# Six PSUM banks for the first turned tiles, and the dt product in full precision behind the sixth block

## What was changed

The ring of turned banks starts with 8 halves (four tiles) that go to banks 5, 6, 7, 2, 3, 4 and again 5, 6; one semaphore counts their reads in order. ScalarE and VectorE take tile 4's square and normalisation ahead of tile 3's copies, and the halving of the taps stands ahead of tile 4's normalisation. The dt weights are padded to 32 columns by the host and loaded ahead of x tile 4; they are used as they are, in f32, so the rounding and the subtraction that made their two halves go. The dt product is no longer four pieces behind blocks 0, 2, 4 and 5 in two banks, but two parts (u_hi, then u_lo) behind blocks 5 and 6; each multiplies all four banks of slots, and each bank of slots has 32 of the 128 output columns. The step sizes, their sums and the cumulated sums follow one block later.

```diff
-DT_AT = (0, 2, 4, 5)
-SIZES_AT = 6
-SUMS_AT = 10
-CUM_AT = 11
+DT_AT = (5, 6)
+SIZES_AT = 7
+SUMS_AT = 11
+CUM_AT = 12
+EARLY_BANKS, EARLY = (5, 6, 7, 2, 3, 4), 8
...
     def use(self, key):
-        return self.at[key] // 2
+        return (self.at[key] - EARLY) // 2
     def in_bank(self, key):
+        if self.at[key] < EARLY:
+            return EARLY_BANKS[self.at[key] % len(EARLY_BANKS)]
         return 3 if not self.bank(key) else 4 if self.at[key] < self.moved else 2
...
-        dt_raw = rows("dt_raw", [P, KT, SSM_HEADS])
-        dt_w = rows("dt_w", [P, KT, 2 * SSM_HEADS], F32R)
+        dt_w = rows("dt_w", [P, KT, 2 * SSM_HEADS])
...
-        dt_ps = [ps[0:2 * SSM_HEADS, 6 + r, :] for r in range(2)]
+        dt_ps = ps[:, 6, :]
...
                 load_w(1)
+                sp.dma_start(dt_w[:, :, :], w_dt).then_inc(dt_in, 16)
+                sp.dma_start(table[:, :], table_in_).then_inc(table_in, 16)
                 load_x(4)
-                sp.dma_start(table[:, :], table_in_).then_inc(table_in, 16)
-                sp.dma_start(dt_raw[:, :, :], w_dt).then_inc(dt_in, 16)
...
                 normalise(3)
                 u_low(2)
+                dve.wait_ge(table_in, 16)
+                dve.tensor_scalar(taps, taps, 0.5, None, ALU.mult).then_inc(taps_halved, 1)
+                dve.wait_ge(taps_halved, 1)
+                normalise(4)
                 u_low(3)
-                normalise(4)
                 normalise(5)
...
-                            dve.wait_ge(dt_hi_made, 1)
-                            dve.tensor_tensor(dt_w[:, :, SSM_HEADS:2 * SSM_HEADS], dt_raw[:, :, :],
-                                              dt_w[:, :, 0:SSM_HEADS].bitcast(F32), ALU.subtract).then_inc(dt_lo_made, 1)
...
                 u_high(2)
                 high(1)
+                square(4)
                 u_high(3)
-                square(4)
                 square(5)
                 for kind, n in STREAM[4:]:
                     if kind == "u":
                         u_high(n)
-                        for i in [6] if n == 4 else [7, 8] if n == 5 else [n + SQUARED_AHEAD]:
+                        for i in [n + 2] if n < 7 else [9, 10] if n == 7 else [n + SQUARED_AHEAD]:
                             if i < TT:
                                 square(i)
-                        if n == 4:
-                            act.wait_ge(dt_in, 16)
-                            act.activation(dt_w[:, :, 0:SSM_HEADS], dt_raw[:, :, :], ACT.Copy).then_inc(dt_hi_made, 1)
...
                 def wait_bank(key):
+                    at = RING.at[key]
+                    if at < EARLY + 2:
+                        seen = at - len(EARLY_BANKS) + 1 if at < EARLY else EARLY_BANKS.index(RING.in_bank(key)) + 1
+                        if seen > 0:
+                            pe.wait_ge(early_read, seen)
+                        return
                     if RING.use(key):
                         pe.wait_ge(turn_read[RING.bank(key)], RING.use(key))
...
-                def dt_products(tb):
-                    if tb == 0:
-                        pe.wait_ge(dt_lo_made, 1)
-                    if tb >= 2:
-                        pe.wait_ge(dt_kept, tb - 1)
-                    for half in range(2):
-                        wait_read(pe, ("turn_u", 4 * tb + 3, half))
+                def dt_products(part):
+                    if part == 0:
+                        pe.wait_ge(dt_in, 16)
+                        for half in range(2):
+                            wait_read(pe, ("turn_u", TT - 1, half))
                     for kk in range(KT):
-                        hi, lo = (slots_of(u[:, kk, :], tb * BANK, BANK, 1) for u in (u_hi, u_lo))
-                        pe.matmul(dt_ps[tb % 2], dt_w[:, kk, :], hi, start=(kk == 0), stop=False)
-                        last = pe.matmul(dt_ps[tb % 2], dt_w[:, kk, :], lo, start=False, stop=(kk == KT - 1))
-                    last.then_inc(dt_part, 1)
+                        for tb in range(TB):
+                            seen = slots_of((u_lo_f32 if part else u_hi_f32)[:, kk, :], tb * BANK, BANK, 1)
+                            last = pe.matmul(dt_ps[tb * 2 * SSM_HEADS:(tb + 1) * 2 * SSM_HEADS, :], dt_w[:, kk, :], seen,
+                                             start=(part == kk == 0), stop=(part == 1 and kk == KT - 1))
+                    if part:
+                        last.then_inc(dt_part, 1)
```

More of the change, by code:

```diff
@@ L397, in build @@
         u_lo = u("u_lo", [P, KT, SLOTS], F32R)
+        u_hi_f32, u_lo_f32 = (u_part[:, :, :].bitcast(F32) for u_part in (u_hi, u_lo))
         w = Rooms(nc, U_END, W_END)
@@ L507, in build @@
         turned = sem("turned")
-        turn_read = [sem(f"turn_read{b}") for b in range(2)]
+        early_read, turn_read = sem("early_read"), [sem(f"turn_read{b}") for b in range(2)]
         w_in_sem = [sem(f"w_in{r}") for r in range(LOW_RING)]
@@ L513, in build @@
             sem(n) for n in ("haloed", "first_tapped", "tapped", "tanh_made", "item_done"))
-        dt_hi_made, dt_lo_made, dt_part, dt_kept, dt_done, dt_step, dt_shaped = (
-            sem(n) for n in ("dt_hi_made", "dt_lo_made", "dt_part", "dt_kept", "dt_done", "dt_step", "dt_shaped"))
+        dt_part, dt_kept, dt_done, dt_step, dt_shaped = (
+            sem(n) for n in ("dt_part", "dt_kept", "dt_done", "dt_step", "dt_shaped"))
         sums_done, reach_made, sized, late_step = (sem(n) for n in ("sums_done", "reach_made", "sized", "late_step"))
@@ L595, in wait_read @@
         def wait_read(eng, key):
+            if RING.at[key] < EARLY:
+                eng.wait_ge(early_read, RING.at[key] + 1)
+                return
             eng.wait_ge(turn_read[RING.bank(key)], RING.use(key) + 1)
@@ L912, in u_low @@
                                           ALU.subtract)\
-                            .then_inc(turn_read[RING.bank(key)], 1)
+                            .then_inc(early_read if RING.at[key] < EARLY else turn_read[RING.bank(key)], 1)
                 def taps_of(b):
@@ L1026, in step_ratio @@
                     op(dve.tensor_tensor(by_bank(dt_a), seen_dt[:, :, :, 0:SSM_HEADS], by_bank(wide(bias_row)), ALU.add))
-                    op(dve.tensor_tensor(by_bank(dt_a), by_bank(dt_a), seen_dt[:, :, :, SSM_HEADS:2 * SSM_HEADS], ALU.add))
                     op(dve.scalar_tensor_tensor(out=dt_b, in0=dt_a, scalar=-1.0, in1=dt_a, op0=ALU.mult, op1=ALU.max))
@@ L1350, in keep_state, with keep_dt @@
                         act.activation(state_t[:, :], ps_state, ACT.Copy).then_inc(state_kept, 1)
-                def keep_dt(tb):
-                    act.wait_ge(dt_part, tb + 1)
-                    act.activation(pairs(dt_fm[tb * 2 * SSM_HEADS:(tb + 1) * 2 * SSM_HEADS, :]), in_order(dt_ps[tb % 2]), ACT.Copy).then_inc(dt_kept, 1)
+                def keep_dt():
+                    act.wait_ge(dt_part, 1)
+                    act.activation(pairs(dt_fm[:, :]), in_order(dt_ps), ACT.Copy).then_inc(dt_kept, 1)
                 def dt_shape():
@@ L1444, in behind @@
                         act.activation(cum_fm[:, :], spread_ps[0:2 * SSM_HEADS, 0:LOC], ACT.Copy).then_inc(cum_kept, 1)
-                    if n - 1 in DT_AT[:-1]:
-                        keep_dt(DT_AT.index(n - 1))
                     if n == DT_AT[-1]:
-                        keep_dt(TB - 1)
+                        keep_dt()
                 def take_k(j, tb):
@@ L1687, in states @@
                                 wait_read(pe, key)
-                            pe.wait_ge(dt_kept, TB)
+                            pe.wait_ge(dt_kept, 1)
                         else:
@@ L1696, in states @@
                     last.then_inc(stated, 1)
-                def dt_products(tb):
-                    if tb == 0:
-                        pe.wait_ge(dt_lo_made, 1)
-                    if tb >= 2:
-                        pe.wait_ge(dt_kept, tb - 1)
-                    for half in range(2):
-                        wait_read(pe, ("turn_u", 4 * tb + 3, half))
-                    for kk in range(KT):
-                        hi, lo = (slots_of(u[:, kk, :], tb * BANK, BANK, 1) for u in (u_hi, u_lo))
-                        pe.matmul(dt_ps[tb % 2], dt_w[:, kk, :], hi, start=(kk == 0), stop=False)
-                        last = pe.matmul(dt_ps[tb % 2], dt_w[:, kk, :], lo, start=False, stop=(kk == KT - 1))
-                    last.then_inc(dt_part, 1)
+                def dt_products(part):
[3 more added lines that the diff above has]
+                            wait_read(pe, ("turn_u", TT - 1, half))
+                    for kk in range(KT):
+                        for tb in range(TB):
[4 more added lines that the diff above has]
+                        last.then_inc(dt_part, 1)
                 def turn_dt():
-                    pe.wait_ge(dt_kept, TB)
+                    pe.wait_ge(dt_kept, 1)
                     for j in range(BANK // P):
@@ L1802, in score @@
                         pe.wait_ge(y_made, X_TILES)
```

(4 more changed lines are left out.)

## The computation

```python
u = rms_norm(hid, norm_pre_w)
proj = einsum('bsd,de->bse', u, w_in)            # every mixer reads this
q, k, v, g_attn, z, xbc, dt_raw = split(proj)    # dt_raw: 16 columns, one for each SSM head
xbc = silu(causal_depthwise_conv(xbc, conv_w, conv_b))
dt = softplus(dt_raw + dt_bias)                  # the step sizes of the scan
y = ssd_chunked(xs, dt, a, b_mat, c_mat) + d_skip * xs
...                                              # gating, attention, output projection, norm, residual
```

## The kernel as it stood

| | before |
|---|---|
| time, median of 3 runs | 808.83 us (807.92 to 830.01) |
| time of the profiled execution | 809.04 us |
| span in the profile, slowest core | 807.1 us (cores 803.9 to 807.1) |
| PE busy | 781.1 us, 97% of the span |
| PEld busy | 658.7 us, 82% |
| DVE busy | 405.6 us, 50% |
| ACT busy | 353.7 us, 44% |
| chain that ended last | 86% PE, 3% DVE, 1% ACT |

### Profiler output for the unedited kernel

The page is one execution under the profiler, slowest core; times in us unless marked ns, Lnnn a source line. Parts: engine busy times, 40 slices in busy tenths (PEclk is TensorE's granted clock), DMA queues, the critical chain, the costliest instruction groups (busy, mean ns, idle before and its releaser), DMA issues.

```text
span 807.1 us, 11833 instructions; the slowest of 8 cores (803.9 to 807.1 us)
## 1 busy us (share of the span) xinstructions
PE 781.1 (97%) x4666; PEld 658.7 (82%) x4666; DVE 405.6 (50%) x741; ACT 353.7 (44%) x703; POOL 179.5 (22%) x139
## 2 busy tenths in 40 slices
PE   6789999999999999999999999999999999999997
PEld 4567787888888888888888888888888888888885
DVE  5567586657656565566351341525233241524554
ACT  5566453356455453563433341524333242424542
POOL 4322051303113123031322223212222222021001
PEclk9899999999999999999999999999999999999999
DMA  8340020101101001011221111110111111014911
GB/s 248 123 128 4 2 78 27 53 2 52 53 1 53 27 28 53 1 52 53 73 78 53 53 54 53 52 30 26 56 48 53 53 53 53 27 53 120 313 64 52
DMA packets 17944, 49.51 MB, mean 61 GB/s; under 512 B 1633, under 2 KB 5857, under 8 KB 17890
## 3 DMA queue, kind: packets, MB, share of 16 engines
q1 hardware_dynamic: 17618, 47.72, 19.5%
q0 software_dynamic: 272, 1.05, 0.4%
HBM read 46.66 MB, written 1.05 MB: 59 GB/s over the span
## 4 chain that ended last, share of the span: by engine, by line
PE 86%; DVE 3%; ACT 1%; issue 1%; DVEq 0%; POOLq 0%; ACTq 0%; POOL 0%
PE ps L1656 20%; PE ps L1658 20%; PE ps L1657 20%; PE ps L1847 3%; PE ps L1818 3%; PE ps L1694 3%; PE ps L1875 2%; PE ps L1677 2%; PE ps L1903 2%; PE ps L1904 2%; PE ps L1905 2%; PE ps L1836 2%; PE ps L1768 1%; DVE conv_out L926 1%; PE ps L1770 1%
## 5 line engine op out<-in xcount | busy, mean ns | idle before, releaser
L1656 PE MATMUL ps<-u_hi,w_hi 128*128 128x512 f32 (+3 forms) x944 | 341.7, 362 | 0.0
L1658 PE MATMUL ps<-u_hi,w_lo 128*128 128x512 f32 (+3 forms) x944 | 331.6, 351 | 0.0
L1657 PE MATMUL ps<-u_lo,w_hi 128*128 128x512 f32 (+3 forms) x944 | 331.1, 351 | 0.0
L790 POOL TENSOR_TENSOR w_lo<-w_raw,w_hi 128x1024 fp32r<-128x1024 f32 x52 | 128.3, 2467 | 493.9 <-ACT w_hi L1278 493.9
L1658 PEld LDWEIGHTS ps<-u_hi,w_lo 128*128 128x128 f32 x944 | 178.7, 189 | 22.5
L1656 PEld LDWEIGHTS ps<-u_hi,w_hi 128*128 128x128 f32 x944 | 179.4, 190 | 21.1 <-issue 0.5
L1657 PEld LDWEIGHTS ps<-u_lo,w_hi 128*128 128x128 f32 x944 | 179.3, 190 | 20.0
L926 DVE SCALAR_TENSOR_TENSOR conv_out<-conv_in,table,conv_out 128x512 f32<-128x512 f32 (+1 forms) x132 | 115.9, 878 | 14.3 <-ACT conv_out L1319 11.0
L1331 ACT ACTIVATE tanh<-conv_out 128x512 f32<-128x512 f32 (+1 forms) x44 | 26.4, 601 | 94.0 <-DVE conv_out L926 94.0
L1169 DVE TENSOR_TENSOR keys_lo<-ps,keys_hi 128x256 fp32r<-128x256 f32 (+2 forms) x40 | 15.9, 434 | 91.6 <-ACT keys_hi L1460 91.6
L1278 ACT ACTIVATE w_hi<-w_raw 128x1024 fp32r<-128x1024 f32 x52 | 54.5, 1047 | 3.0 <-PE ps L1658 3.0
(11 more groups left out here) (198 smaller groups left out, 927.2 us busy)
## 6 DMA issues: line engine op xcount, KB each, us to landing
w_raw<-in_w_in SPq DMA_DIRECT2D x52, 512.0 KB, 3.5
late<-in_w_out SPq DMA_DIRECT2D x16, 512.0 KB, 9.9
x_tok<-in_x SPq DMA_DIRECT2D x14, 512.0 KB, 5.3
x_tok_last<-in_x SPq DMA_DIRECT2D x2, 512.0 KB, 8.3
late<-y POOLq DMA_DIRECT2D x1, 1024.0 KB, 5.7
x_res<-in_x SPq DMA_DIRECT2D x1, 1024.0 KB, 12.2
out<-o_tok SPq DMA_DIRECT2D x4, 256.0 KB, 2.1
masks<-in_masks SPq DMA_DIRECT2D x1, 896.0 KB, 4.6
```

The lines of the kernel that those rows point to most:

```text
L790: pool.tensor_tensor(w_lo[t % LOW_RING][:, :, :], w_raw[t % LOW_RING][:, :, :], w_hi[t % HIGH_RING][:, :, :].bitcast(F32), ALU.subtract).t ...
L1656: pe.matmul(dst, hi[:, kk, :], u_of[kk], start=(kk == 0), stop=False)
L1657: pe.matmul(dst, hi[:, kk, :], u_of[KT + kk], start=False, stop=False)
L1658: last = pe.matmul(dst, lo[:, kk, :], u_of[kk], start=False, stop=(kk == KT - 1))
```

## A guess before measuring

TensorE, busy for 97% of the span, was taken to bound the kernel. The terms -22 + 14 + 3 - 1 gave about -6 us, so 803 us was predicted, range 797 to 813 us.

## Timing with the edit

The edit cost 0.68% of the run time.

| | before | after |
|---|---|---|
| median | 808.89 us | 814.16 us |
| ratio of after to before | | 1.0068, 95% interval 1.0053 to 1.0083 |
| span in the profile, slowest core | 807.1 us | 812.1 us |
| PE busy | 781.1 us | 783.1 us |

What follows compares the result with a forecast made beforehand.

Steps and rivals of the forecast that it cites:

- old dt and its wait: Woven front: PE's 4.44 us wait for low dt weights and the four old dt products leave, about 22 us less.
- new dt: 64 full-precision matmuls come in; if four quarters overlap as two halves do, they take about 14 us.
- given back in the front: Woven stretches: VectorE already busy 8.3 to 8.6 of 10 us, so without dt fillers PE meets its pace; 3 us lost.
- six banks: At the start: save perhaps 1 us, since high and low weights and the arrival of x come last anyhow.
- overlap of the quarters: New dt product: four column quarters overlap as two halves did, so 64 matmuls take about 14 us, not some 56.
- risk named as the strongest: New dt product: quarters overlap only two at a time, dt 28 us, time about 817 us (one at a time, 845).

## Afterwards

### Why the prediction was wrong

The prediction was 803 us, from the sum of -22 us (old dt and its wait), +14 us (new dt), +3 us (given back in the front) and -1 us (six banks). The kernel took 814.16 us against 808.89 us.

**The main cause of the loss is a term that the sum put at nothing, without a reason: what dt feeds was moved behind a wait of ScalarE, which cost 6.5 us.** The change puts the step sizes behind block 7 instead of block 6. There ScalarE's first work is to round the next weight tile, which must wait until TensorE has finished block 7. In the changed kernel ScalarE sat for 5.62 us in that wait while dt had been turned at 100.3 us; the tanh of block 6, for which VectorE stood still for 9.44 us, and the shaping of dt followed, and the copy that empties the projection bank of block 7 came at 112.72 us. TensorE, which by then multiplies blocks of only 260 columns, ran out of free banks and waited 1.9 and 2.7 us, and after that second wait its matmuls of 260 columns started 0.22 us apart instead of 0.12 (granted clock 0.50 from 119 to 125 us, the level of 1.2 GHz). Moving tanh and the shaping ahead of that rounding, with nothing else changed, took the kernel to 807.63 us: 6.5 us back, from 0.7% slower than before to 0.2% faster. In the kernel before, the shaping began at 97.31 us, ahead of that rounding, and the copy of block 7 came at 108.91 us. The Trainium skill, "Perfetto Trace Analysis", under "Tensor Engine Instruction (MATMUL, LD_WEIGHTS)", says that ScalarE, VectorE and GpSimd take their instructions strictly in order; the trace agrees: ready work stood from 100.3 us behind a rounding that started at 105.13 us.

**What is given back in the front: right mechanism, but the term was 3 us and measured about 7.** The prediction gave 3 us back because VectorE was already busy for over 8 us in 10. The dt times themselves were as in the sum, 22 us out and 14 us in. But when dt is turned, the changed kernel is only about 1.1 us ahead on core 7 (95.2 us before; 100.3 us after, less the 6.2 us from 85.59 to 91.78 of the one block that it has done more). So about 7 of the 8 us had been given back by then. TensorE's wait of 4.44 us at the first old piece and that piece's slow 6.29 us were counted as pure gain; yet VectorE worked through taps and normalisations in that time, and without the pieces TensorE waits for it instead (8.3 us for u_lo after 28 us, 3.2 us before). VectorE's timeline in the changed kernel shows it at that place, without a pause:

```profile
33.85 2.32 DVE L935 SCALAR_TENSOR_TENSOR conv_out<-conv_in,table,conv_out 128x512 f32<-128x512 f32 x3
36.09 1.28 DVE L920 TENSOR_TENSOR u_lo<-ps,u_hi 128x512 fp32r<-128x512 f32 x2
37.28 1.28 DVE L913 SCALAR_TENSOR_TENSOR x_tok<-x_tok,stat,w_row 128x1024 f32<-128x1024 f32 x1
```

Tile 6 is turned by TensorE at 31.05 us, but VectorE takes the three taps of block 0 first and reads the bank at 36.09 us; tile 7 is turned only at 36.92 us, after a wait of 1.77 us. With those taps cut to 32 of 512 columns in blocks 0 to 4, the kernel with tanh and shaping ahead of the rounding went from 807.63 to 802.33 us, and the kernel before, with its pieces as fillers, only from 809.44 to 807.50 us. So about 3.4 us more of the same VectorE work count once the pieces are gone from the front; what the rest of the 7 us is was not taken apart.

**The overlap of the quarters: right.** 14 us were forecast for 64 full-precision matmuls, from ten on column halves that took half of their time one after the other; the two parts took 7.0 us each. The Trainium skill, "TensorEngine Tiling (Array Packing)", under "Key Properties", says that tiles of the array work independently, and the trace agrees for four column quarters: 0.22 us for each matmul of 512 columns, where one alone took 1.87 us at the slow pace of the kernel's start. At the fast pace that is some 0.9 us, an estimate from eight transposes that took 1.94 us at the start and 1.04 us later. The risk named as the strongest, that more than two quarters would not overlap, was the wrong one.

**The six banks: 1 us forecast, nothing measured.** With the banks and the reordered front alone the kernel took 809.14 us (ratio 0.9999, 0.9987 to 1.0011). TensorE's wait for u_lo in the first 28 us (2.5 us before) went, but it waited 0.6 us longer there for normalised x and 1.3 us longer for u_lo in the front behind it. That x comes last at the start anyhow was the forecast's reason for so little; the wait in the front was not in it.

**The place of dt, apart from its form.** The old product moved to the new place took 821.42 us, so the place costs whatever the form. The new form in the same place took 7 us less, but that is not the price of the form alone: with the old one, TensorE waited 3.06 us for a bank that ScalarE emptied only behind block 6, and 2.1 us had been lost ahead of the first piece.

### What to carry to other kernels

When work is moved, follow what it feeds: list what each in-order engine has ahead of the consumers at the new place, and what that waits for; here one rounding of weights ahead of a ready chain cost 6.5 us, more than the 6 us that the whole change was to bring. A wait that is removed counts as gain only if nobody else used its time: work on the bottleneck engine that lies between waits for a second engine is a filler, and taking it away brings little until that second engine is lighter (here 1.1 us was left of the 8 us by which dt itself got shorter). And test the two apart: a reordering on one engine, or the same cut of work with and without the fillers, tells quickly which of them holds the time.

### What the runs showed of the hardware that was not expected

In the changed kernel VectorE's last step of block 6, usually 0.7 us, took 2.47 us while GpSimd's subtraction of the weights ran; with tanh and the shaping of dt moved ahead of the rounding, and so of that subtraction, it took 0.69 us. Timeline of VectorE and of GpSimd after, then of VectorE with the reordering:

```profile
106.75 2.47 DVE L947 SCALAR_TENSOR_TENSOR conv_out<-tanh,conv_out 128x512 f32<-128x512 f32 x1 [9.44 <-ACT tanh L1335]
...
106.27 2.40 POOL L799 TENSOR_TENSOR w_lo<-w_raw,w_hi 128x1024 fp32r<-128x1024 f32 x1 [9.51 <-ACT w_hi L1282]
```

```profile
100.07 0.69 DVE L947 SCALAR_TENSOR_TENSOR conv_out<-tanh,conv_out 128x512 f32<-128x512 f32 x1 [2.76 <-ACT tanh L1335]
```

So the late rounding cost the chain twice, once by the wait and once by some 1.8 us beside the subtraction that follows it. TensorE's waits of 0.8 us (before) and 1.2 us (with the reordering) ahead of the first `cb` product go with such a step too: VectorE's last step for c_own took 1.96 and 1.92 us while a subtraction of GpSimd ran, and the same step one block earlier 0.29 us in both kernels. The Trainium skill, "SBUF — State Buffer", under "SBUF: two separate sides", says that a VectorE operation with two inputs in SBUF and a GpSimd operation that reads SBUF exclude each other for a whole instruction; the trace agrees, as VectorE's step ends at 109.22 us, about 0.6 us after GpSimd's at 108.67 us.
